# Delta scan: the Grams of keys are kept in DRAM and loaded for the last four steps

**Profiler page.** The page is one execution under the profiler, slowest core; times in us unless marked ns, Lnnn a source line. Parts: engine busy times, 40 slices in busy tenths (PEclk is TensorE's granted clock), DMA queues, the critical chain, the costliest instruction groups (busy, mean ns, idle before and its releaser), DMA issues.

```text
span 2243.5 us, 25806 instructions
## 1 busy us (share of the span) xinstructions
PE 2092.6 (93%) x10573; PEld 1149.1 (51%) x10573; DVE 908.9 (41%) x1512; ACT 486.4 (22%) x886; POOL 236.8 (11%) x173
## 2 busy tenths in 40 slices
PE   8999999999999999799999898989898978999998
PEld 5885554455676686444333333333332325865444
DVE  2447757873566554400110010101010104786954
ACT  2445645512222410100000000000000002332323
POOL 1420000302333021000000000000000004222000
PEclk9999999999999999899999999999999999999999
DMA  7220110022222344289999999999999996211111
GB/s 259 76 98 18 38 38 20 2 67 57 76 76 76 124 150 197 113 337 428 427 428 427 428 427 428 428 427 428 428 427 427 428 428 243 99 57 57 61 57 38
DMA packets 98857, 496.36 MB, mean 221 GB/s; under 512 B 10485, under 2 KB 37651, under 8 KB 73651
## 3 DMA queue, kind: packets, MB, share of 16 engines
q1 hardware_dynamic: 98739, 494.70, 54.8%
HBM read 491.21 MB, written 3.47 MB: 220 GB/s over the span
## 4 chain that ended last, share of the span: by engine, by line
PE 54%; DMA 19%; DVE 4%; ACT 1%; issue 1%; DVEq 0%; ACTq 0%
PE PS L2052 9%; DMA R<-w_up 8%; PE PS L2023 8%; DMA SL<-w_up 8%; PE PS L1189 6%; PE PS L1912 4%; PE PS L2755 4%; PE PS L2732 3%; PE PS L1997 2%; PE PS L1936 2%; DMA SL<-w_down 2%; DMA SL<-w_gate 2%; PE PS L3223 1%; PE PS L3217 1%; PE PS L2751 1%
## 5 line engine op out<-in xcount | busy, mean ns | idle before, releaser
L2023 PE MATMUL PS<-R 128*64 128x512 f32 x1024 | 230.4, 597 | 32.8 <-DMA R<-w_up 25.3
L2023 PE MATMUL PS<-SL,R 128*64 128x512 f32 x1024 | 227.6, 595 | 24.9 <-DMA SL<-w_gate 16.2
L2337 DVE TENSOR_TENSOR HT<-HT,PS 128x512 f32<-128x512 f32 x32 | 20.6, 684 | 368.0 <-PE PS L2023 368.0
L2023 PEld LDWEIGHTS PS<-SL,R 128*64 128x64 f32 x1024 | 72.5, 137 | 177.3 <-issue 127.0
L2023 PEld LDWEIGHTS PS<-R 128*64 128x64 f32 x1024 | 70.0, 137 | 181.8 <-issue 125.7
L2342 DVE COPY HT<-PS 64x512 f32<-64x512 f32 x16 | 10.9, 683 | 303.7 <-PE PS L2053 303.7
L2052 PE MATMUL PS<-SL,HT 128*64 128x512 f32 x256 | 114.4, 594 | 13.4 <-ACT HT L2167 6.2
L2052 PE MATMUL PS<-R,HT 128*64 128x512 f32 x256 | 114.3, 594 | 12.7 <-ACT HT L2167 7.0
L859 PE MATMUL PS<-HT,SL 128*128 128x512 f32 x256 | 115.0, 603 | 0.8 <-PEq L282 0.8
L2053 PE MATMUL PS<-SL,HT 128*64 128x512 f32 x256 | 114.9, 596 | 0.0
L2053 PE MATMUL PS<-R,HT 128*64 128x512 f32 x256 | 114.8, 595 | 0.0
(11 more groups left out here) (493 smaller groups left out, 3578.0 us busy)
## 6 DMA issues: line engine op xcount, KB each, us to landing
R<-w_gate SPq DMA_DIRECT2D x32, 2048.0 KB, 35.4
SL<-w_gate SPq DMA_DIRECT2D x32, 2048.0 KB, 33.9
SL<-w_up SPq DMA_DIRECT2D x32, 2048.0 KB, 32.8
R<-w_up SPq DMA_DIRECT2D x32, 2048.0 KB, 32.8
SL<-w_down SPq DMA_DIRECT2D x31, 2048.0 KB, 35.4
R<-w_down SPq DMA_DIRECT2D x28, 2048.0 KB, 28.5
SL<-w_in SPq DMA_DIRECT2D x18, 2048.0 KB, 7.9
SL<-grow SPq DMA_DIRECT2D x32, 256.0 KB, 3.7
```

What stands on the lines that cost most here:

```text
L2023: m = pe.matmul(banks[n][half * CAP:(half + 1) * CAP, :], XC[x // 2 % 2][:, 2 * j + k, toks], w[:, k, (2 * half + n) * 512:(2 * half + n + ...
```

**Old kernel.**

| what | before |
|---|---|
| time, median of 3 (us) | 2245.78 |
| profiled execution: time / span (us) | 2245.28 / 2243.5 |
| TensorE busy in the span (us) | 2092.6 (93%) |
| VectorE / ScalarE / GpSimd busy (us) | 908.9 / 486.4 / 236.8 |
| ScalarE copy of a full PSUM bank, line 1441 (us) | 0.60 |
| VectorE products to the end of the transposes, start 631.72 to 636.28 (us) | 4.56 |
| Gram of keys, line 1238: matmuls, first and last start (us) | 128, 496.7 to 714.7 |

**Task.**

```python
def gated_delta_rule_chunked(q, k, v, g, beta):
    ...
    decay = jnp.where(incl, jnp.exp(jnp.where(incl, gdiff, 0.0)), 0.0)
    k_beta = k * beta[..., None]
    a_mat = jnp.where(strict, jnp.einsum('bhnid,bhnjd->bhnij', k_beta, k) * decay, 0.0)
    t_mat = a_mat + jnp.eye(GDN_CHUNK, dtype=jnp.float32)
    ...
    sol = lax.linalg.triangular_solve(t_mat, rhs, left_side=True, lower=True, unit_diagonal=True)
    ...
    qk = jnp.where(incl, jnp.einsum('bhnid,bhnjd->bhnij', q, k) * decay, 0.0)
    ...
    def step(state, inp):
        qk_c, qd_c, kd_c, u_c, w_c, gl_c = inp
        v_new = u_c - jnp.einsum('bhcd,bhde->bhce', w_c, state)
        o_c = (jnp.einsum('bhcd,bhde->bhce', qd_c, state)
               + jnp.einsum('bhij,bhje->bhie', qk_c, v_new))
        state = state * gl_c[..., None, None] + jnp.einsum('bhcd,bhce->bhde', kd_c, v_new)
        return state, o_c
...
    o_fwd = gated_delta_rule_chunked(qg, kg, vg, g_f, beta_f)
    flip = lambda t: jnp.flip(t, axis=1)
    o_bwd = flip(gated_delta_rule_chunked(flip(qg), flip(kg), flip(vg), flip(g_b), flip(beta_b)))
```

**Patch.** The Gram of keys is made for the first four steps alone. ScalarE copies each from PSUM to a buffer GK in SBUF, SyncE stores GK in DRAM, and the last four steps load their Grams from there into GK behind the row of factors. VectorE's product reads GK in place of the PSUM bank in all eight steps. (In the diff, `names` gains "gk_out", "gk_kept0" and "gk_kept1", and the semaphores of gram_in are cleared with the others.)

```diff
...
         place = lambda reg, i: reg[:, i * 512:(i + 1) * 512].rearrange("p (h n) -> p h n", h=4)
         bufs = [{"RR": place(SL[0], 2 * d), "BV": place(SL[0], 2 * d + 1), "QK1": place(SL[0], 4 + 2 * d), "QD1": place(SL[0], 5 + 2 * d),
                  "QK0": place(SL[2], 2 * d), "QD0": place(SL[2], 2 * d + 1), "BR": place(SL[2], 4 + d), "AT": place(SL[2], 6 + d),
-                 "XT0": place(SL[1], 2 * d), "XT1": place(SL[1], 2 * d + 1)} for d in range(2)]
+                 "XT0": place(SL[1], 2 * d), "XT1": place(SL[1], 2 * d + 1),
+                 "GK": SL[1][:, 2816 + 512 * d:3328 + 512 * d].rearrange("p (h n) -> p h n", h=4)} for d in range(2)]
+        grams = nc.dram_tensor("grams", [2 * NT, P, 512], F32, kind="Internal").ap()
         sub = SL[2][:, 3584:4096]
         PM = SL[1][:, 2048:2176].rearrange("p (h n) -> p h n", h=4)
         PMw = SL[1][:, 2176:2432].rearrange("p (h n) -> p h n", h=4)
...
         OG = SL[3][:, :]
         ogT = OG.rearrange("p (h s) -> p h s", h=HEADS)
...
         row_in = [sem(f"row_in{i}") for i in range(4)]
         brow_in = [sem(f"brow_in{d}") for d in range(2)]
+        gram_in = [sem(f"gram_in{d}") for d in range(2)]
         PAIRS = [(s, hg) for s in range(NT) for hg in range(2)]
 
         def all4(ap):
...
         def goes_on(n):
 
             return PAIRS[n][0] < NT - 1
+
+        KNOWN = len(PAIRS) // 2
+
+        def gram_at(n, d):
+
+            s, hg = PAIRS[n]
+            return grams[2 * chunk(s, d) + hg]
 
         def fresh(n):
 
...
                             sp.wait_ge(E4["kt_done"], 4)
                         src = grow[64 + mats(c, d, heads):68 + mats(c, d, heads), :]
                         sp.dma_start(flat(B["BR"]), src.rearrange("(o h) t -> o (h t)", o=1).to_broadcast([P, 512])).then_inc(brow_in[d], 16)
+                        if n >= KNOWN:
+                            for kept in ("gk_kept0", "gk_kept1"):
+                                sp.wait_ge(E4[kept], 16 * KNOWN)
+                            sp.dma_start(flat(B["GK"]), gram_at(n, d)).then_inc(gram_in[d], 16)
+
+                def keep_gram(n):
+                    for q, d, c, heads, B, W in each(n):
+                        sp.wait_ge(E4["gk_out"], q + 1)
+                        sp.dma_start(gram_at(n, d), flat(B["GK"])).then_inc(E4[f"gk_kept{d}"], 16)
 
                 sp.wait_ge(inv["rows"], 16)
                 load_piece(2)
...
                 for m in range(3, KD + 2):
                     load_piece(m)
                 rows(1)
+                keep_gram(0)
                 for n in range(len(PAIRS)):
                     for i in range(2):
                         if i == 1 and 1 <= n < len(PAIRS) - 1:
                             rows(n + 1)
+                        if i == 1 and n + 1 < KNOWN:
+                            keep_gram(n + 1)
                         m = extra(n, i)
                         if m is not None and m + 2 < len(EXTRA):
                             load_piece(m + 2)
...
                 def gram_k(n):
                     for q, d, c, heads, B, W in each(n):
                         if n:
-                            pe.wait_ge(E4["AT_ready"], q - 1)
+                            pe.wait_ge(E4["gk_out"], q - 1)
                         else:
                             pe.wait_ge(E4["lt_ready"], 4)
                         for i, h in enumerate(heads):
...
                         scan_o(n - 1)
                     if now:
                         widest_P(n)
-                    if ahead:
+                    if n + 1 < KNOWN:
                         gram_k(n + 1)
                     if now:
                         widest_X(n)
...
                     for q, d, c, heads, B, W in each(n):
                         act.wait_ge(E4["row_read"], q + 1)
                         a(cp(W["QD"], W["QD"], ACT.Exp), E4["dec_ready"])
+
+                def evict_gram(n):
+                    for q, d, c, heads, B, W in each(n):
+                        act.wait_ge(E4["gk_done"], q + 1)
+                        if n:
+                            act.wait_ge(E4["AT_ready"], q - 1)
+                            act.wait_ge(E4[f"gk_kept{d}"], 16 * n)
+                        a(cp(flat(B["GK"]), bank(d, 1)[:, :], ACT.Copy), E4["gk_out"])
 
                 def diagonal(n):
 
...
 
                 for m in range(1, KD - 1):
                     attended(m)
+                evict_gram(0)
                 decays(0)
                 attended(KD - 1)
                 for k in (0, 2):
...
                     if ahead:
                         decays(n + 1)
                         diagonal(n + 1)
+                    if n + 1 < KNOWN:
+                        evict_gram(n + 1)
                     more(n, 1)
 
             @block.gpsimd
...
                 def products(n):
                     for q, d, c, heads, B, W in each(n):
                         dve.wait_ge(E4["ba_ready"], q + 1)
-                        dve.wait_ge(E4["gk_done"], q + 1)
-                        v(tt(B["AT"], f4(bank(d, 1)[:, :]), B["BR"], ALU.mult), E4["AT_ready"])
+                        if n < KNOWN:
+                            dve.wait_ge(E4["gk_out"], q + 1)
+                        else:
+                            dve.wait_ge(gram_in[d], 16 * (n - KNOWN + 1))
+                        v(tt(B["AT"], B["GK"], B["BR"], ALU.mult), E4["AT_ready"])
                     for q, d, c, heads, B, W in each(n):
                         dve.wait_ge(E4["gq_done"], q + 1)
                         v(tt(W["QK"], f4(bank(d, 2)[:, :]), W["QK"], ALU.mult), E4["qk_ready"])
```

More of the change, by code:

```diff
@@ L1062, in build @@
         names = ("zero", "kt_done", "lt_ready", "y_ready", "bk_done", "x32a", "x32d", "xd_act", "xd_dve", "xop", "x64",
-                 "gk_done", "gq_done", "row_read", "diff_ready", "qe_ready", "dec_ready", "ba_ready", "qd_ready", "AT_ready", "qk_ready",
+                 "gk_done", "gk_out", "gk_kept0", "gk_kept1", "gq_done", "row_read", "diff_ready", "qe_ready", "dec_ready", "ba_ready", "qd_ready", "AT_ready", "qk_ready",
                  "P_done", "P_ready", "XO_done", "XO_ready", "XOT_done", "XOT_ready", "wP_done", "wP_ready", "XX_done", "XL_ready",
@@ L1798, in expert_slab @@
                     quarter_in.append((slab_in[4 + k], slab_n[4 + k]))
-            spent.extend([inv["fac"], inv["both"], inv["rows"], *piece_in, first_done, *row_in, *brow_in,
+            spent.extend([inv["fac"], inv["both"], inv["rows"], *piece_in, first_done, *row_in, *brow_in, *gram_in,
                           *[E4[n] for n in E4 if n not in ("qq4", "sq4", "ss4", "rstd4", "og_ready")]])
```

**Forecast.** TensorE's list and VectorE's path from row load to line 1260 were taken to pace the delta scan; 1.7 + 0.5 - 0.6 = +1.6 us gave 2247.2 us, range 2243.5 to 2250.5.

**Effect.** New time over old: 1.0095, so slower.

The changed kernel takes 2266.39 us (median of four, 2264.38 to 2271.3) against 2246.24 us beside it: the ratio is 1.0095, with a 95% interval of 1.0083 to 1.0107. It is slower by 20 us. The profiled execution took 2266.19 us, with a span of 2264.4 us.

The account below looks back on a forecast made before the run.

Parts of the forecast that it names:

- keeps all its operations: Delta scan, VectorE's path from row load to transposes: operations unchanged, and kept Grams, loaded behind the decay rows, expected in time.
- the sum: Delta scan: 1.7 us third step plus 0.5 us fourth, minus 0.6 us regained, +1.6 us, under 0.1% of the whole.
- VectorE's path and TensorE's list almost level: Delta scan, before line 1260: VectorE's path barely trails, TensorE's list at most 0.4 us too long in fifth step's preparation.
- ScalarE's copies did delay the product: Early steps: two added evictions, 0.60 us each, behind diagonal copies; about 1.7 us later in third step, 0.5 in fourth.
- The matmuls taken out: TensorE: four Gram groups, 1.98 us each, 7.9 us removed; only 0.3 + 0.3 = 0.6 us comes back.
- the rival that was named for a slower end: Gram loads delay second direction's factor row and product 1.3 us in four steps; with evictions 7 us, 2253 us; slower: 0.10.

**Why the prediction was wrong.**

**Main cause.** The kernel lost 20 us (2246.24 to 2266.39) because VectorE's product of Gram and factors, on the path that ends each step, was moved from a PSUM operand to a second SBUF operand. There it stretches beside GpSimd's multiplications of the queries and of the values: six pairs took 3.01 + 2.37 + 3.16 + 2.73 + 2.82 + 2.37 = 16.5 us in place of 6 x 1.42 = 8.5 us, and in two steps the product also waited 1.8 us for ScalarE's copy of the Gram. In four of the steps the longer waits of TensorE were followed by a stretch at half its clock. With the product reading PSUM in all steps, and the copies, stores, loads and all Gram matmuls in place, the kernel took 2245.98 us; with the same work and the product reading SBUF, behind ScalarE's copy in the early steps, 2267.34 us.

**The step that failed.** The prediction said that VectorE's path "keeps all its operations" and took them at their old durations, so the sum had no term for them. The operations stayed and one of them changed its price: 0.69 us a product with one operand in PSUM, up to 1.71 us with both in SBUF, 7.9 us in the six steps. Making GpSimd wait until the products were done, with nothing else altered, brought all of them back to 0.69 us and the kernel to 2254.86 us. The trace before had a sign of it. VectorE's minimum with the mask (line 1581), whose two operands lie in SBUF, has a median of 0.69 us; in the chain of waits one instance takes more than twice that, beside a GpSimd product that ran from 686.13 to 687.39:

```profile
686.18 1.77 DVE SL L1581
```

The Trainium skill, "SBUF — State Buffer", section "Who interferes with whom", states that a VectorE instruction with two SBUF inputs contends with a GpSimd instruction that reads SBUF, and that one with at most one SBUF input, outside the 2-port modes, does not. The traces agree with both halves: up to 1.71 us against 0.69 us for the same 128x512 product, each beside GpSimd's multiplications.

**The sum, by rows.** For TensorE, its wait for VectorE's last transpose grew from 4.7 to 22.1 us, +17.4, and its waits for ScalarE where the Grams had stood by 2.2. Four more steps than before began at the lower clock; in one of them the stretch from the first inverse matmuls to the end of the scan's outputs took 18.3 us (642.93 to 661.21) and 15.8 before (636.61 to 652.42), so +2.5, and some +10 us in the four. The Grams taken out are -7.9 us. That is 21.7 us of the 22.1 by which the six steps from the start of the second to the start of the eighth grew. The path through VectorE gives the same: 13.9 us of delays on it (7.9 of stretch, 3.6 of waits for the copy, 2.4 for rows that came late) and the 10 us at the lower clock, less some 1.5 us by which TensorE had been later than VectorE in four of the six steps before, make about 22.4.

**The clock was not in the prediction at all.** At a granted clock of 1.00 (2.4 GHz) TensorE made a 128x128 matmul of the queries' Gram in 275 ns, at 0.50 (1.2 GHz) in 421 ns. In the changed kernel the group behind waits of 2.7 to 4.4 us ran at the lower level, and behind one of 2.07 us at the higher. The length of the wait alone does not decide it: with GpSimd held back a group behind a wait of 1.7 us ran at 421 ns, and without stores and loads one behind 2.2 us at 275 ns. Where the clock fell, a delay of VectorE was paid once as a wait and again in the matmuls after it. Keeping the Grams on TensorE held the clock in two of the later steps and gained nothing (2267.34 us): there the time went into the matmuls, and the products stretched by another 1.8 us. What the clock costs by itself no run shows.

**What was right.** The prediction had VectorE's path and TensorE's list almost level, so that a delay on VectorE would show in the time. ScalarE's copies did delay the product, by 1.8 us in the third and in the fourth step; 1.7 us had been forecast for the third, and for the fourth 0.5 us at the end of its transposes. The matmuls taken out bought next to nothing, as said: even with all products back at 0.69 us and the Grams left out the kernel took 2251.52 us, above the one before. And the rival that was named for a slower end, Gram loads that hold up the rows of factors and so the product, was not it: from the second step on VectorE's products waited for ScalarE's copy alone (3.6 us in all) and never for a load, its wait for the rows of decays grew by 2.4 us in all, and without any store or load the kernel took 2266.54 us.

**What to carry to other kernels.**

When a change moves an operand of a VectorE instruction from PSUM to SBUF, price that instruction anew: if it then has two SBUF operands and GpSimd reads SBUF at that time, it can take more than twice as long, as here (0.69 to 1.71 us). Look at what GpSimd does in the same microseconds, and if the instruction ends a path, keep the PSUM operand or hold GpSimd's work back. Work taken from an engine that waits for another comes back as waiting, and on TensorE such waits were followed by half the clock in four of the six steps here.

**What the runs showed of the hardware.**

- A 128x512 fp32 product on VectorE with one PSUM operand took 691 ns in all twelve instances beside GpSimd's multiplications; with both operands in SBUF, beside the same work, 691 to 1712 ns. With both in SBUF and GpSimd held back, 691 to 693 ns.
- GpSimd pays as well: its multiplication of the values (line 1525 after) took 2.49 to 2.82 us a pair in the steps with stretched products, 2.17 us before.
- ScalarE's copies out of PSUM, some 2 MB of stores and as much of loads in the scan (eight buffers of 128x512 fp32 each way) moved nothing that could be measured, once the product read PSUM (ratio 1.0, 0.999 to 1.001).
